# The order of block work and weight splits in the first layer's input groups

## The chip, the core and the metric

The kernel runs on one core of a Trainium2 chip. The metric is the device time of one execution in microseconds, start to end. The engines are named as in the profile: PE (matrix multiply), PEld (its weight loads), ACT (ScalarE), DVE (VectorE), POOL (GpSimd) and SP (SyncE, which issues most of the DMAs).

## What is computed

Two layers of a decoder trunk on 256 tokens of width 1024, in float32. What matters here is the start of a layer:

```python
c_act = jax.nn.silu(c)
for layer in range(2):
    mod = c_act @ w_mod[layer] + b_mod[layer]
    shift, scale, gate = jnp.split(mod, 3, axis=-1)
    hdn = rms_norm(x, norm_w[layer]) * (1.0 + scale) + shift
    q1, k1, v1, g1, q2, k2, v2, g2 = jnp.split(hdn @ w_in[layer], 8, axis=-1)
    ...  # attention of four kinds, gates, y @ w_out[layer]
    x = x + gate * y
```

`hdn` is the layer's input to the projection: x, normalised, transposed, and for each of its 1024 features multiplied by a scale and moved by a shift that come out of `w_mod`.

## The kernel before

**Precision in parts.** PE's fast format keeps fewer bits than float32, so each operand of a projection is split in two: the high part is a copy rounded to that format, the low part is the difference. A product is then three matmuls (high by high, high by low, low by high). For weights, ACT makes the high part (`split_hi`, line L478, tile `w_hi`) and DVE the low part (`split_lo`, line L751, tile `w_lo`), in pieces of 128x1024 elements, 512 KB each. For the layer's input, ACT makes `hy_hi` (L506) and DVE `hy_lo` (L805).

**Groups of the first layer's input.** The 1024 features are 8 blocks of 128, taken in four pairs p = 0 to 3 (groups 0 to 3 below). The projections K1, Q1 and V1 of layer 0 run pair by pair: for each p first K1, then Q1, then V1, each for two halves of the tokens, 6 matmuls a half. Group p needs three weight pieces, 3p (first, K1), 3p+1 (second, Q1) and 3p+2 (third, V1). In each group:
- SP issues the DMAs of four tiles of `w_mod` and the three weight pieces. All share a ring of 7 buffers (`raw`), so each issue waits until the tile that was there 7 loads ago is used up: a product (L771) or a low part (L751) of DVE.
- DVE makes four products with the conditioning (`take_mod`, L771), which give the shift and scale of two blocks, then three small operations (L779 to L781, the last one signals `ab_ok`).
- PE transposes the pair's blocks into the bank `turned` (p even) or `mixed` (p odd) well before: pairs 0 and 1 ahead of the first projection, pair 2 behind group 0's projections, pair 3 behind group 1's.
- ACT makes the two blocks `y` out of that bank with scale and shift (L502 x2, waits for `ab_ok`), then `hy_hi` (L506). DVE follows with `hy_lo` (L805).
- PE's first matmul of K1 for the pair waits for `hy_lo` (`h_ok`) and the first piece's low part; the first of Q1 for the second piece's low part, the first of V1 for the third's (`lo_done`, counted in the order of pieces). All of these matmuls are at L1082.

Each engine takes its instructions strictly in the order in which its program lists them, and that order is written out by hand. In groups 1 to 3 ACT's order is: high part of the first piece, high part of the second, the two `y`, `hy_hi`, high part of the third. DVE's is: four products, the small operations, low part of the first, low part of the second, `hy_lo`, low part of the third. Group 0 has `hy_hi` and `hy_lo` right behind the first piece's part.

**What follows.** Behind group 3 ACT splits the next pieces (12, 13, ...), squares the K1 and Q1 results (L615, tile `sq`), DVE sums the squares (L890, `n_ms`), both make the reciprocal root (L467 to L471, L756, L757), and DVE writes the normalised tile `qn` (L916), which PE transposes (L1109, `turn_norm`) in between its projections: the first of these transposes comes behind V1's first half of group 3. The transfers of later pieces and of the rest of `w_mod` go on in the same ring of 7 buffers.

Of the kernel before, what the change touches and what calls it, by code (L numbers as in the profile page):

```python
# [74 lines left out]
def split_before(n):  # L75

    i = SPLIT.index(n) - PIECES
    return SPLIT[i] if i >= 0 else None


def slot(n):
    return SPLIT.index(n) % PIECES


def split_count(n):
    return SPLIT.index(n) + 1
# [215 lines left out]
def program(nc, x, w_mod, w, a_lambda, vectors, consts, out):  # L302
    with ExitStack() as ctx:
# [107 lines left out]
        def raw_tile(key):  # L411
            if key[0] == "w" and key[1] in HELD:
                return held[HELD.index(key[1])]
            return raw[:, place[key] % RAW, :, :]

        def wait_raw(eng, key):
            if key[0] == "w" and key[1] in HELD:
                return eng.wait_ge(held_in[HELD.index(key[1])], 16)
            eng.wait_ge(raw_full[place[key] % RAW], 16 * (place[key] // RAW + 1))

        def wait_step(eng, at):
            eng.wait_ge(step_ok, at + 1)
# [39 lines left out]
        def _(act):  # L462
# [10 lines left out]
            def split_hi(n):  # L473

                wait_raw(act, ("w", n))
                if split_before(n) is not None:
                    wait_step(act, LAST[split_before(n)])
                nc.scalar.activation(w_hi[:, slot(n), :, :], raw_tile(("w", n)), ACT.Copy).then_inc(hi_done, 1)  # L478
# [11 lines left out]
            def first_blocks(p):  # L490


                split_hi(3 * p)
                if p:
                    split_hi(3 * p + 1)
                key, b = ("first", p), (turned, mixed)[p % 2]
                freed = (turn_act, mix_act)[p % 2]
                (wait_turned, wait_mixed)[p % 2](act, key)
                act.wait_ge(ab_ok, p + 1)
                for i in range(2):  # L500
                    k = 2 * p + i
                    j = nc.scalar.activation(y[:, k, :], b[:, i * S:(i + 1) * S], ACT.Identity,  # L502
                                             scale=v[:, V_A + k:V_A + k + 1], bias=v[:, V_B + k:V_B + k + 1])
                j.then_inc(freed, 1)
                act.wait_ge(freed, (turned_free, mixed_free)[p % 2](key))
                nc.scalar.activation(hy_hi[:, 2 * p:2 * p + 2, :], y[:, 2 * p:2 * p + 2, :], ACT.Copy).then_inc(h_hi_ok, 1)  # L506
                for n in range(3 * p + (2 if p else 1), 3 * p + 3):
                    split_hi(n)


# [12 lines left out]
            for t in range(2):  # L523
                nc.scalar.activation(x_diag[:, t, :], ident, ACT.Copy, scale=x_t[:, t:t + 1]).then_inc(diag_ok, 1)
            first_blocks(0)
            act.wait_ge(vec_c, 2)
            nc.scalar.activation(v[:, V_LAM + 2:V_LAM + 4], v[:, V_LAM:V_LAM + 2], ACT.Exp).then_inc(act_c, 1)
# [103 lines left out]
            for layer in range(LAYERS):  # L631
                for g in range(STEPS):
# [6 lines left out]
                    if at in H_AT:  # L639
                        first_blocks(H_AT.index(at) + 1)  # L640
# [72 lines left out]
                    for c in (G1, G2):  # L713
                        for s in range(2):
                            n = 4 * layer + 2 * (c - G1) + s
# [20 lines left out]
        def _(dve):  # L736
# [11 lines left out]
            def split_lo(n):  # L748

                dve.wait_ge(hi_done, split_count(n))  # L750
                nc.vector.tensor_tensor(w_lo[:, slot(n), :, :], raw_tile(("w", n)),  # L751
                                        w_hi[:, slot(n), :, :], ALU.subtract).then_inc(lo_done, 1)
# [10 lines left out]
            def take_mod(m):  # L763

                layer, kind, k = m
                i = mods.index(m)
                wait_raw(dve, ("mod", m))
                if i == 0:
                    dve.wait_ge(c_ok, 2)
                tile = raw_tile(("mod", m)).rearrange("p a b -> p (a b)")  # L770
                nc.vector.tensor_tensor_reduce(out=tile, in0=tile, in1=c_rows[:, :], scale=1.0, scalar=0.0,  # L771
                                               op0=ALU.mult, op1=ALU.add,
                                               accum_out=col(V_MOD + KB * (3 * layer + kind) + k)).then_inc(mod_done, 1)

            def take_scale(layer, k, n):

                b, o, m = R_BMOD + 3 * KB * layer + k, KB * layer + k, V_MOD + 3 * KB * layer + k
                dve.wait_ge(mod_done, 2 * (k + 2) if layer == 0 else 16 + 24)
                nc.vector.tensor_tensor(col(V_B + o, n), col(m, n), cols[:, b:b + n], ALU.add)  # L779
                link(nc.vector.tensor_tensor(col(V_TMP, n), col(m + KB, n), cols[:, b + KB:b + KB + n], ALU.add))  # L780
                nc.vector.scalar_tensor_tensor(out=col(V_A + o, n), in0=col(V_TMP, n), scalar=1.0,  # L781
                                               in1=col(V_NW + o, n), op0=ALU.add, op1=ALU.mult).then_inc(ab_ok, 1)
# [7 lines left out]
            def first_blocks(p):  # L790

                for m in FIRST_MODS[p][0 if p else 1:]:
                    take_mod(m)
                take_scale(0, 2 * p, 2)
                split_lo(3 * p)
                if p:
                    split_lo(3 * p + 1)
                h_lo(p + 1, slice(2 * p, 2 * p + 2), slice(0, S))
                for n in range(3 * p + (2 if p else 1), 3 * p + 3):
                    split_lo(n)  # L800

            def h_lo(n, blocks, ts):

                dve.wait_ge(h_hi_ok, n)
                nc.vector.tensor_tensor(hy_lo[:, blocks, ts], y[:, blocks, ts], hy_hi[:, blocks, ts],  # L805
                                        ALU.subtract).then_inc(h_ok, 1)
# [20 lines left out]
            dve.wait_ge(x_seed2, 1)  # L827
            refine(x_ms[:, 0:2], x_y[:, 0:2], x_t[:, 0:2]).then_inc(x_rms, 1)
            first_blocks(0)
            dve.wait_ge(lam_in, 16)  # L830
            for i in range(2):
# [134 lines left out]
            for layer in range(LAYERS):  # L966
                for g in range(STEPS + layer):
                    at = STEPS * layer + g
                    if at in H_AT:
                        first_blocks(H_AT.index(at) + 1)  # L970
# [446 lines left out]
```

## Time and profile before

| | |
|---|---|
| time, median of 3 runs | 324.5 us (324.22 to 324.6) |
| the profiled execution's own time | 324.23 us |
| its span, first to last instruction | 322.4 us |
| busy PE, DVE, ACT | 299.4, 235.2, 196.9 us (93, 73, 61% of the span) |
| HBM read | 68.95 MB |

The busy shares are averages over stages that have different limits. A row of a timeline gives the start from the span's beginning, the busy time, the engine, the line of the kernel, the tile written and those read, the shape and, in brackets, how long the engine had been idle before and what ended it. "x2" is two instructions merged into one row. Two instructions of an engine overlap a little in their busy times, so the time from one start to the next is shorter than the busy time.

### The profile page before, as it was taken

Reading aid. Unit: us, or ns where it says so; the run is one execution under the profiler, and the core shown is the slowest. Engines: PE = TensorE matmul, PEld = TensorE weight load, DVE = VectorE, ACT = ScalarE, POOL = GpSimd, SP = SyncE. Lnnn points to the kernel's source line nnn. Section 1 sums busy time; section 2 is a strip of 40 time slices with the busy share of each in tenths; the row PEclk is TensorE's granted clock in tenths of the full one; section 3 lists DMA queues with packets and bytes.
Section 4 is the critical chain, followed back from the end, with each engine's and each line's share of the span. In section 5 each row is a group of like instructions: output and inputs, shape, how many; then the busy total and the mean of one; then the engine's idle time right before and its main releaser. Section 6 shows DMA issues by size and latency. Waiting matters only on the chain.

```text
span 322.4 us, 4790 instructions
## 1 busy us (share of the span) xinstructions
PE 299.4 (93%) x1709; PEld 237.6 (74%) x1709; DVE 235.2 (73%) x480; ACT 196.9 (61%) x401; POOL 16.2 (5%) x24
## 2 busy tenths in 40 slices
PE   3498998999998999989999999999999999899995
PEld 2476876777555688886576888888987799798783
DVE  3898999998886697698957457989773547638633
ACT  3625568736745687998256446556664798959400
POOL 0000000000000942020000000000000000000000
PEclk9999999999999999999999999999999999999998
DMA  7999999495678958688752315679547148000011
GB/s 253 363 401 411 405 406 399 147 328 180 248 265 255 332 203 317 216 329 320 260 196 65 133 65 195 209 256 305 209 155 277 48 143 273 23 0 2 0 67 65
DMA packets 19879, 70.31 MB, mean 218 GB/s; under 512 B 2192, under 2 KB 2576, under 8 KB 19856
## 3 DMA queue, kind: packets, MB, share of 16 engines
q1 hardware_dynamic: 19280, 67.91, 58.4%
q0 software_dynamic: 576, 2.10, 1.7%
q8 instruction: 14, 0.23, 0.3%
q14 instruction: 9, 0.07, 0.1%
HBM read 68.95 MB, written 1.05 MB: 217 GB/s over the span
## 4 chain that ended last, share of the span: by engine, by line
PE 68%; DVE 12%; ACT 9%; DMA 5%; issue 3%; SPq 1%; ACTq 0%; DVEq 0%
PE proj L1082 46%; PE score L1082 13%; DMA raw<-in_w 5%; PE mixed L1082 5%; DVE raw L771 4%; DVE w_lo L751 3%; PE turned L1127 2%; ACT w_hi L478 2%; PE turned L1109 2%; DVE y L946 1%; DVE gt L938 1%; DVE probs L1021 1%; ACT y L502 1%; ACT gt L627 1%; SPq L449 1%
## 5 line engine op out<-in xcount | busy, mean ns | idle before, releaser
L751 DVE TENSOR_TENSOR w_lo<-raw,w_hi 128x1024 fp32r<-128x1024 f32 x68 | 82.3, 1222 | 14.1 <-ACT w_hi L478 13.6
L478 ACT ACTIVATE w_hi<-raw 128x1024 fp32r<-128x1024 f32 x68 | 70.6, 1050 | 17.8 <-DMA raw<-in_w 16.7
L1082 PE MATMUL proj<-w_hi,hy_hi 128*128 128x512 f32 x144 | 60.0, 417 | 4.8 <-DVE hy_lo L805 4.4
L771 DVE CUSTOM_DVE_ANT_0 raw<-raw,c_rows 128x1024 f32<-128x1024 f32 x48 | 59.0, 1251 | 0.0
L1082 PE MATMUL proj<-w_lo,hy_hi 128*128 128x512 f32 x144 | 56.9, 395 | 0.0
L1082 PE MATMUL proj<-w_hi,hy_lo 128*128 128x512 f32 x144 | 56.8, 394 | 0.0
L1082 PE MATMUL proj<-hy_hi,w_hi 128*128 128x256 f32 x176 | 52.5, 298 | 0.0
L1082 PE MATMUL proj<-hy_lo,w_hi 128*128 128x256 f32 x176 | 49.7, 283 | 0.0
L1082 PE MATMUL proj<-hy_hi,w_lo 128*128 128x256 f32 x176 | 49.7, 283 | 0.0
L1082 PEld LDWEIGHTS proj<-w_hi,hy_hi 128*128 128x128 f32 x144 | 27.5, 191 | 13.0 <-issue 3.9
L1082 PEld LDWEIGHTS proj<-hy_hi,w_hi 128*128 128x128 f32 x176 | 33.6, 191 | 2.1 <-issue 2.1
L1082 PEld LDWEIGHTS proj<-hy_lo,w_hi 128*128 128x128 f32 x176 | 33.6, 191 | 0.2 <-issue 0.2
L1082 PEld LDWEIGHTS proj<-hy_hi,w_lo 128*128 128x128 f32 x176 | 33.6, 191 | 0.0
L1082 PEld LDWEIGHTS proj<-w_hi,hy_lo 128*128 128x128 f32 x144 | 27.5, 191 | 6.1
L1082 PEld LDWEIGHTS proj<-w_lo,hy_hi 128*128 128x128 f32 x144 | 27.6, 191 | 5.4 <-issue 0.5
L581 ACT ACTIVATE probs<-logits,stat 128x128 f32<-128x128 f32 (+1 forms) x48 | 21.3, 446 | 6.7 <-DVE stat L853 6.7
L1082 PE MATMUL proj<-raw,y 128*128 128x512 f32 x48 | 22.4, 595 | 0.0
L548 ACT ACTIVATE probsT<-turned 128x384 f32<-128x384 f32 x20 | 9.7, 483 | 17.9 <-PE turned L1127 17.9
L890 DVE TENSOR_REDUCE n_ms<-sq 128x8 f32<-128x512 f32 (+1 forms) x13 | 9.4, 726 | 11.3 <-ACT sq L615 9.8
L1021 DVE SCALAR_TENSOR_TENSOR probs<-score,logits 128x384 f32<-128x384 f32 x8 | 4.1, 552 | 17.0 <-ACT logits L692 17.0
L1082 PE MATMUL score<-w_hi,hy_hi 128*128 128x512 f32 x40 | 16.1, 402 | 0.0
L1082 PE MATMUL score<-w_lo,hy_hi 128*128 128x512 f32 x40 | 15.6, 390 | 0.0
(147 smaller groups left out, 439.8 us busy)
## 6 DMA issues: line engine op xcount, KB each, us to landing
raw<-in_w SPq DMA_DIRECT2D x76, 512.0 KB, 4.7
raw<-in_w_mod SPq DMA_DIRECT2D x48, 512.0 KB, 5.7
xs<-in_x SPq DMA_DIRECT2D x1, 1024.0 KB, 5.2
qT<-in_w POOLq DMA_DIRECT2D x2, 512.0 KB, 6.5
kT<-in_w POOLq DMA_DIRECT2D x2, 512.0 KB, 8.4
out_x<-xs SPq DMA_DIRECT2D x4, 256.0 KB, 2.0
cst<-in_constants SPq DMA_DIRECT2D x1, 520.0 KB, 6.3
logits<-in_a_lambda SPq DMA_DIRECT2D x1, 128.0 KB, 12.1
```

Of the source, the lines that this page charges most:

```text
L449: sp.dma_start(raw_tile(key), whence.rearrange("p (k n) -> p k n", k=2)).then_inc(raw_full[i % RAW], 16)
L478: nc.scalar.activation(w_hi[:, slot(n), :, :], raw_tile(("w", n)), ACT.Copy).then_inc(hi_done, 1)
L502: j = nc.scalar.activation(y[:, k, :], b[:, i * S:(i + 1) * S], ACT.Identity, scale=v[:, V_A + k:V_A + k + 1], bias=v[:, V_B + k:V_B + k + 1])
L548: nc.scalar.activation(probsT[:, (2 * j + o) % 4, :], turned[:, 0:MAPW], ACT.Copy).then_inc(turn_act, 1)
L581: i = nc.scalar.activation(probs[:, M % 4, cs], logits[:, M % 2, cs], ACT.Exp, scale=-1.0, bias=st[:, tile:tile + 1], accum_out=st[:, 2 + ...
L751: nc.vector.tensor_tensor(w_lo[:, slot(n), :, :], raw_tile(("w", n)), w_hi[:, slot(n), :, :], ALU.subtract).then_inc(lo_done, 1)
L771: nc.vector.tensor_tensor_reduce(out=tile, in0=tile, in1=c_rows[:, :], scale=1.0, scalar=0.0, op0=ALU.mult, op1=ALU.add, accum_out=col(V_M ...
L890: nc.vector.reduce_sum(n_ms[:, n % 2, heads * s:heads * s + heads], src.rearrange("p (h d) -> p h d", h=heads), axis=AX.X).then_inc(ms_ok, 1)
L1021: nc.vector.scalar_tensor_tensor(out=probs[:, (2 * i + o) % 4, :], in0=score[o][:, 0:MAPW], scalar=0.0, in1=logits[:, o, :], op0=ALU.max, ...
L1082: return nc.tensor.matmul(o, a, b, start=start, stop=stop, skip_group_check=True)
L1109: i = nc.tensor.transpose(turned[:, b * P:(b + 1) * P], qn[:, s, b * P:(b + 1) * P], ident)
L1127: i = nc.tensor.transpose(turned[:, b * P:(b + 1) * P], probs[:, (2 * j + o) % 4, b * P:(b + 1) * P], ident)
```

## The change

The change is in two functions called `first_blocks`, one of ACT's program and one of DVE's. For the groups 1 to 3 the high part of the second piece moves on ACT from ahead of the two `y` and `hy_hi` to behind them, and the low part of the second piece moves on DVE from ahead of `hy_lo` to behind it. All four groups then have the same order. The number of instructions, the order of pieces, the order of the DMAs and PE's program stay as they are.

```diff
--- before.py
+++ after.py
@@ -491,8 +491,6 @@
 
 
                 split_hi(3 * p)
-                if p:
-                    split_hi(3 * p + 1)
                 key, b = ("first", p), (turned, mixed)[p % 2]
                 freed = (turn_act, mix_act)[p % 2]
                 (wait_turned, wait_mixed)[p % 2](act, key)
@@ -504,7 +502,7 @@
                 j.then_inc(freed, 1)
                 act.wait_ge(freed, (turned_free, mixed_free)[p % 2](key))
                 nc.scalar.activation(hy_hi[:, 2 * p:2 * p + 2, :], y[:, 2 * p:2 * p + 2, :], ACT.Copy).then_inc(h_hi_ok, 1)
-                for n in range(3 * p + (2 if p else 1), 3 * p + 3):
+                for n in range(3 * p + 1, 3 * p + 3):
                     split_hi(n)
 
 
@@ -793,10 +791,8 @@
                     take_mod(m)
                 take_scale(0, 2 * p, 2)
                 split_lo(3 * p)
-                if p:
-                    split_lo(3 * p + 1)
                 h_lo(p + 1, slice(2 * p, 2 * p + 2), slice(0, S))
-                for n in range(3 * p + (2 if p else 1), 3 * p + 3):
+                for n in range(3 * p + 1, 3 * p + 3):
                     split_lo(n)
 
             def h_lo(n, blocks, ts):
```

## Rows read from the trace of the kernel before

**Rows 1.** The page's clock row of 40 slices, and the chain that ended last

```profile
PEclk9999999999999999999999999999999999999998
...
PE 68%; DVE 12%; ACT 9%; DMA 5%; issue 3%; SPq 1%; ACTq 0%; DVEq 0%
```

**Rows 2.** PE in order of time: start, us, line, tiles, count [idle before]

```profile
28.89 0.51 PE L1082 MATMUL proj<-w_hi,hy_hi 128*128 128x512 f32 x1 [1.24 <-DVE hy_lo L805]
...
38.49 0.50 PE L1082 MATMUL proj<-w_hi,hy_hi 128*128 128x512 f32 x1 [0.21 <-DVE hy_lo L805]
...
47.64 0.50 PE L1082 MATMUL proj<-w_hi,hy_hi 128*128 128x512 f32 x1 [0.70 <-DVE hy_lo L805]
...
55.96 0.66 PE L1109 MATMUL turned<-cst,qn 128*128 128x128 f32 x4 [1.22 <-DVE qn L916]
```

**Rows 3.** The chain that ended last, 47 to 51 us: start, us, what

```profile
46.99 0.61 DVE hy_lo L805
...
47.64 3.03 PE proj L1082 x12
```

**Rows 4.** ACT in order of time, groups 2 and 3

```profile
34.83 1.06 ACT L478 ACTIVATE w_hi<-raw 128x1024 fp32r<-128x1024 f32 x1 [0.54 <-DMA raw<-in_w]
35.80 1.00 ACT L502 ACTIVATE y<-turned,v 128x256 f32<-128x256 f32 x2
36.83 0.63 ACT L506 ACTIVATE hy_hi<-y 128x512 fp32r<-128x512 f32 x1
37.37 1.04 ACT L478 ACTIVATE w_hi<-raw 128x1024 fp32r<-128x1024 f32 x1
...
43.78 1.06 ACT L478 ACTIVATE w_hi<-raw 128x1024 fp32r<-128x1024 f32 x1 [0.20 <-DMA raw<-in_w]
44.81 1.02 ACT L502 ACTIVATE y<-mixed,v 128x256 f32<-128x256 f32 x2
```

**Rows 5.** DVE in order of time, groups 1 to 3

```profile
25.29 2.51 DVE L751 TENSOR_TENSOR w_lo<-raw,w_hi 128x1024 fp32r<-128x1024 f32 x2 [0.61 <-ACT w_hi L478]
...
29.09 1.23 DVE L751 TENSOR_TENSOR w_lo<-raw,w_hi 128x1024 fp32r<-128x1024 f32 x1 [0.25 <-ACT w_hi L478]
...
35.40 0.16 DVE L781 SCALAR_TENSOR_TENSOR v<-v 128x2 f32<-128x2 f32 x1
35.48 2.35 DVE L751 TENSOR_TENSOR w_lo<-raw,w_hi 128x1024 fp32r<-128x1024 f32 x2
37.75 0.68 DVE L805 TENSOR_TENSOR hy_lo<-y,hy_hi 128x512 fp32r<-128x512 f32 x1
...
39.59 1.22 DVE L771 CUSTOM_DVE_ANT_0 raw<-raw,c_rows 128x1024 f32<-128x1024 f32 x1
...
44.56 0.16 DVE L781 SCALAR_TENSOR_TENSOR v<-v 128x2 f32<-128x2 f32 x1
```

**Rows 6.** ACT, then DVE, in order of time behind group 3

```profile
47.70 1.06 ACT L478 ACTIVATE w_hi<-raw 128x1024 fp32r<-128x1024 f32 x1 [0.25 <-DMA raw<-in_w]
48.98 1.06 ACT L478 ACTIVATE w_hi<-raw 128x1024 fp32r<-128x1024 f32 x1 [0.22 <-DMA raw<-in_w]
49.94 0.58 ACT L615 ACTIVATE sq<-proj 128x512 f32<-128x512 f32 x1
...
47.51 2.51 DVE L751 TENSOR_TENSOR w_lo<-raw,w_hi 128x1024 fp32r<-128x1024 f32 x2
50.56 0.69 DVE L890 TENSOR_REDUCE n_ms<-sq 128x8 f32<-128x512 f32 x1 [0.54 <-ACT sq L615]
...
52.29 1.46 DVE L890 TENSOR_REDUCE n_ms<-sq 128x8 f32<-128x512 f32 x2
...
55.22 1.29 DVE L916 TENSOR_TENSOR qn<-proj,n_t 128x512 f32<-128x512 f32 x2
```

**Rows 7.** SyncE's issues in order of time: start, us, count

```profile
36.72 3.30 SPq L449 DMA_DIRECT2D raw<-in_w  x3
```

**Rows 8.** Stretch, length; busy of PE, PEld, DVE, ACT, POOL; PEclk, DMA, GB/s

```profile
17.00:20.00 3.00, 3.00 (x8) 2.32 (x8) 2.97 (x7) 0.98 (x2) 0.00 (x0) 1.00 1.02 418
```

## Prediction, made before the changed kernel was run

> **What bounds the kernel now.** I read the page first (span, engine shares, the chain that ended last), then the rows of TensorE (PE) in order of time to find where it waits, and then ScalarE (ACT), VectorE (DVE) and SyncE's issues in the stretch from 24 to 56 us, where the change acts. The reader is to see in [rows 1] that PE makes 68% of the chain that ended last and that its granted clock is at the top level in all but the last slice: what delays PE for good delays the end. In [rows 2] the four waits of PE in this stretch stand: each of the groups p = 1, 2, 3 opens with the matmul of K1, which waits for hy_lo (L805), for 1.24, 0.21 and 0.70 us; the fourth, 1.22 us before the transpose at 55.96, is for qn (L916), the normalised K1. The first three are what this change can shorten, 2.15 us in all. The fourth is fed by DVE and ACT and not by the speed of PE, so it decides what of a gain or a loss is left.
>
> **The change part by part.** No instruction is added or removed. In groups 1 to 3 one ACT instruction, w_hi of the second piece (1.06 us), moves from ahead of y and hy_hi to behind them, and one DVE instruction, w_lo of the second piece (1.14 us of DVE's time: two take 2.27 in [rows 5], 35.48 to 37.75), from ahead of hy_lo to behind it. Group 0 stays. No DMA is moved in program order, but SP's issues wait for w_lo, so they move with it.
>
> The steps from one instruction to the next, from [rows 3 to 5]: the two y take 1.03 us (35.80 to 36.83); hy_hi ends 0.63 later, but the w_hi behind it starts already 0.54 after it (36.83 to 37.37); another engine follows an end by about 0.03 us; y follows the scale's end by 0.09 (44.56+0.16 to 44.81); the w_lo behind hy_lo comes 0.61 after it (the chain's 46.99, 0.61) if it is ready; PE's first matmul comes 0.74 us after hy_lo's start (37.75 to 38.49).
>
> *Group 1.* The first w_lo starts at 25.29, so its w_hi (1.06 us) ran from 24.20; the scale row stands ahead of that w_lo on DVE and is done. y starts 0.97 after w_hi's start (as 34.83 to 35.80), at 25.17, hy_hi 26.20, hy_lo 26.20+0.66 = 26.86. PE could begin at 27.6, and the transposes of group 2's blocks ahead of it in its queue end there too (28.89-1.24 = 27.65): 1.24 earlier. The second w_hi runs from 26.74 to 27.80, its w_lo from 27.83, the third w_lo from 28.97. It was 29.09, so DVE comes out 0.12 ahead.
>
> *Group 2.* DVE is 0.12 early: the scale row (L781) starts at 35.28 and ends at 35.44. y on ACT waits for it (ab_ok), not for w_hi, which was ready: it moves from 35.80 to 35.53 only. hy_hi 36.56, hy_lo 37.22, PE 37.96: 0.53 earlier than 38.49. But DVE finished the first w_lo at 36.50 and stands idle for 0.72 us, where before it worked off the second w_lo. ACT now holds the second w_hi until y and hy_hi are out: 37.10 to 38.16, although its piece landed at 34.8 [rows 4]. So its w_lo starts at 38.19, after 0.36 us more of idle DVE, the third at 39.33, and the next group's first product (L771) at 40.47 in place of 39.59 [rows 5]: DVE is 0.88 late. This is the step on which the forecast rests: w_hi of the second piece used to fill ACT while it waited for the scale, and its w_lo filled DVE while ACT made y and hy_hi. Both covers are gone.
>
> *Group 3.* All of DVE up to the scale row shifts by 0.88: it ends at 45.60 (44.72 before, with y at 44.81). y 45.69, hy_hi 46.72, hy_lo 47.38, PE 48.12 in place of 47.64: 0.48 late, since 0.88 lost meets 0.4 gained. Second w_hi 47.26 to 48.32, w_lo 48.35; third w_hi from 48.22, w_lo 49.49. The next piece's w_hi is ready to go at 49.20, the one after at 50.17, and the Square of K1 (L615) follows at 51.13 instead of 49.94 [rows 6]. The w_lo of that next piece runs from 50.62 to 51.76; Square ends at 51.71, so the sum of squares (L890) starts at about 51.76 instead of 50.56, with ACT and DVE arriving together: 1.20 late. From there to qn DVE works without a pause: 0.60 (sum), 1.13 (w_lo), 0.60+0.60 (two sums; their 1.46 before is 0.60+0.18 of waiting+0.68, the last one's busy time), 1.13 (w_lo), 0.42 (two small ones): qn at 51.76+4.48 = 56.24, against 55.22. That is 1.02 late, and the transpose on PE goes from 55.96 to 56.98. PE arrives there at 54.74+0.48 = 55.22 (55.96-1.22 is 54.74) and waits 1.76.
>
> *What lies beside.* The w_lo are late on DVE, but PE's 12 matmuls of K1 take 3.03 us [rows 3], so the second pieces' w_lo ends (29.05, 39.4 and 49.6) all come before K1 is through (30.4, 40.8, 50.9): nothing. *DMA.* The issue that waits for the second w_lo of group 2 moves from 37.9 (the middle of the three at 36.72, [rows 7]) to 39.4. Its piece landed at 43.76 [rows 4]; even if all 1.5 us are passed on that is 45.3, and it is wanted at 47.26 now. The pieces that ACT waited for at 47.70 and 48.98 [rows 6] are issued behind DVE's products, 0.88 later; passed on whole they land at 48.56 and 49.84, before 49.20 and 50.17: nothing either.
>
> *Behind 56 us.* All that follows on ACT and DVE is released by PE's steps or queued behind what is, with transfers ahead of need (w_lo, w_hi and products keep their order). I carry the 1.02 us over at full size. Bounds: below, PE's own shift at group 3, 0.48, if the norm chain absorbs the rest; above, the 1.98 us by which the third w_lo of group 3 is late (49.49 against 47.51), if none of the idle time behind it takes it up. The nearest rows, those of qn, say 1.02.
>
> **The sum.** -0.12 (group 1), +1.00 (group 2), +1.10 (group 3, to the third w_lo) make 1.98 us on DVE. Taken up by idle time that stands in [rows 6]: 0.16 inside the two w_lo from 47.51 (2.51 busy against 2.27+0.08), 0.62 from the second one's last step (48.80+1.14) to the sum at 50.56, 0.18 between the two sums. Left: 1.02 us. The profiled execution took 324.23 us (span 322.4 and 1.8 around it), giving 325.25. The runs have a median of 324.5, 0.27 higher, giving 325.5. I take 325.4.
>
> **A rule weighed: the clock.** The longest wait of PE between its projections here is 1.24 us, and the page's clock digit stays at 9 over it [rows 1, 2]. The new waits are about 1.0 us (group 2), 1.7 (group 3) and 1.76 (qn), longer than any in this stretch. At its first projections, behind longer idling, PE did 8 matmuls in 3 us [rows 8], against 12 in 3.03 us later [rows 3], though the granted clock is 1.00 in both. If it fell to that pace behind a new wait, 8 matmuls would cost 8 x (0.375-0.253) = 1.0 us, and up to 1.6 at twice the good spacing. The Trainium skill ("TensorE: Matmul & The Clock Gate", "What's actually happening") says that the full clock is released by activity and taken back after idleness; by that the waits are a risk, of 1.0 to 1.6 us on the sum, and no row of this trace shows what 1.8 us of idling does.
>
> **The rivals.**
> - *The gain comes as meant, and the norm eats it (no change).* If ACT got y out as soon as the scale is ready and its second w_hi did not hold up DVE, hy_lo would be 1.14 us earlier in groups 2 and 3 with DVE's total unchanged. qn at 55.22 hangs on DVE's and ACT's order, not on PE's start, so PE would wait 2.3 in place of 1.22 us there: 324.2 to 324.8. For: DVE's continuous rows from 30.4 to 50. Against: the second w_hi stands behind hy_hi in ACT's program.
> - *Faster.* The mechanism is PE's: DVE waited 0.54 us for Square at 50.56 [rows 6]; were that wait to go with an earlier K1, and the 0.16 ahead of it, qn would be up to 0.7 us earlier: 323.7. It decides only if DVE is not late in group 3, that is if the second w_hi's move costs less than 0.4 us a group. Against: 0.88 by the rows.
> - *Slower by the pace*: 325.3 and 1.0 to 1.6 more = 326.3 to 326.9, from the paragraph above.
> - *The same loss, smaller*: 0.48 only, if qn's chain has slack that I don't see; 324.9, within the bound of no change.
>
> **How the numbers follow.** Forecast (loss of 0.7 to 1.5) 0.66; gain eaten 0.10; smaller loss 0.10; faster 0.08; pace or a larger loss 0.06. A measurement of this kernel tells about 0.2%, 0.65 us, from no change. Slower: 0.66+0.06, less some at the edge, 0.70. Within 0.2%: 0.10+0.10+0.02 = 0.21. Faster: 0.09. The range 324.4 to 326.3 takes in both bounds of the shift (324.5+0.48 and about 324.5+1.8) and the upper half of "gain eaten"; it leaves out the faster case and the pace at its worst.
>
> **What would show it.** In the changed trace: PE's first K1 matmul at about 27.6, 38.0 and 48.1; DVE idle for about 0.7 us before hy_lo and 0.36 us before the second w_lo in group 2, the releasers being hy_hi and w_hi; the first product of group 3 at 40.5; ACT's second w_hi starting right behind hy_hi with no DMA wait; qn at 56.2 and PE's wait for it at 1.8 us. From there on every PE row about 1.0 us late. It is wrong if DVE starts the products of group 3 before 40.0, if qn stays at 55.2, or if a later wait of PE shrinks by what came in.

## The result, and the profile after

The changed kernel takes 325.26 us (median of 20 runs, 324.88 to 326.52), the kernel before 324.55 us (20 runs, 324.02 to 325.43): ratio 1.0022 with a 95% interval of 1.0014 to 1.0030, some 0.7 us slower. 325.4 had been forecast, from a loss of 1.02 us worked out on the trace. The profiled execution took 325.04 us with a span of 323.3, against 322.4 before: 0.9 more.

The page's rows that answer to [rows 1]: PE has one point less of the chain, DVE and ACT one more each. The 7 in the clock row lies at PE's first projections, at 16 to 24 us. Their matmuls are 0.43 us apart at first in the kernel before as well, where the row shows a 9, so it is no difference between the two kernels.

```profile
PEclk9979999999999999999999999999999999999999
...
PE 67%; DVE 13%; ACT 10%; DMA 5%; issue 2%; SPq 1%; ACTq 0%; DVEq 0%
```

PE in order of time, changed kernel (start, us, then the idle time before in brackets). The lines of the code are four lower than before, so L1078 is the matmul and L1105 the transpose. To be read against [rows 2]: K1 of group 1 follows the transposes without a wait, at 27.54; group 2 is 0.58 earlier, group 3 0.43 later, the K1 transpose 0.93 later.

```profile
27.54 0.50 PE L1078 MATMUL proj<-w_hi,hy_hi 128*128 128x512 f32 x1
...
37.91 0.50 PE L1078 MATMUL proj<-w_hi,hy_hi 128*128 128x512 f32 x1 [1.03 <-DVE hy_lo L801]
...
48.07 0.50 PE L1078 MATMUL proj<-w_hi,hy_hi 128*128 128x512 f32 x1 [1.69 <-DVE hy_lo L801]
...
56.89 0.66 PE L1105 MATMUL turned<-cst,qn 128*128 128x128 f32 x4 [1.69 <-DVE qn L912]
```

ACT in order of time, to be read against [rows 4]: y waits for the scale (DVE L779) where it waited for nothing, then hy_hi, and only then the second and third high parts; the second, which had waited 0.54 us for its transfer, no longer does. The last row holds four: second and third of group 3 and two of the pieces behind.

```profile
33.14 1.06 ACT L478 ACTIVATE w_hi<-raw 128x1024 fp32r<-128x1024 f32 x1 [4.48 <-DMA raw<-in_w]
35.44 1.02 ACT L500 ACTIVATE y<-turned,v 128x256 f32<-128x256 f32 x2 [1.24 <-DVE v L779]
36.50 0.63 ACT L504 ACTIVATE hy_hi<-y 128x512 fp32r<-128x512 f32 x1
37.03 1.99 ACT L478 ACTIVATE w_hi<-raw 128x1024 fp32r<-128x1024 f32 x2
...
47.19 3.89 ACT L478 ACTIVATE w_hi<-raw 128x1024 fp32r<-128x1024 f32 x4
```

DVE in order of time, against [rows 5] and [rows 6]. In [rows 5] not one row from 35.40 to 44.56 has a bracket: DVE never waited in that stretch. Here it waits 0.67 us for hy_hi and 0.25 for the second high part, and the same again in group 3. The next group's first product is at 40.38 instead of 39.59.

```profile
35.27 1.22 DVE L749 TENSOR_TENSOR w_lo<-raw,w_hi 128x1024 fp32r<-128x1024 f32 x1
37.16 0.69 DVE L801 TENSOR_TENSOR hy_lo<-y,hy_hi 128x512 fp32r<-128x512 f32 x1 [0.67 <-ACT hy_hi L504]
38.11 2.36 DVE L749 TENSOR_TENSOR w_lo<-raw,w_hi 128x1024 fp32r<-128x1024 f32 x2 [0.25 <-ACT w_hi L478]
40.38 1.22 DVE L769 CUSTOM_DVE_ANT_0 raw<-raw,c_rows 128x1024 f32<-128x1024 f32 x1
...
47.32 0.69 DVE L801 TENSOR_TENSOR hy_lo<-y,hy_hi 128x512 fp32r<-128x512 f32 x1 [0.67 <-ACT hy_hi L504]
48.27 3.50 DVE L749 TENSOR_TENSOR w_lo<-raw,w_hi 128x1024 fp32r<-128x1024 f32 x3 [0.25 <-ACT w_hi L478]
51.68 0.68 DVE L886 TENSOR_REDUCE n_ms<-sq 128x8 f32<-128x512 f32 x1
...
56.14 1.29 DVE L912 TENSOR_TENSOR qn<-proj,n_t 128x512 f32<-128x512 f32 x2
```

From the K1 transpose on, the two chains that ended last run 0.9 us apart. Their last two rows of DVE (start, us, what), before and then changed:

```profile
318.48 0.70 DVE sq L960
...
319.20 0.69 DVE xs L963
```

```profile
319.37 0.70 DVE sq L956
...
320.10 0.69 DVE xs L959
```

### The profile page after: what moved, and what is told of

Read it like the earlier page. It is cut to its first block, busy times and chain, and to the rows that moved or that the text cites. A ratio compares the mean times of both kernels' runs of the same rounds, so it can differ in the third digit from the quotient of the medians.

```text
span 323.3 us, 4790 instructions
## 1 busy us (share of the span) xinstructions
PE 298.9 (92%) x1709; PEld 237.4 (73%) x1709; DVE 235.0 (73%) x480; ACT 196.5 (61%) x401; POOL 16.2 (5%) x24
## 4 chain that ended last, share of the span: by engine, by line
PE 67%; DVE 13%; ACT 10%; DMA 5%; issue 2%; SPq 1%; ACTq 0%; DVEq 0%
PE proj L1078 45%; PE score L1078 13%; DMA raw<-in_w 5%; PE mixed L1078 5%; DVE w_lo L749 4%; DVE raw L769 4%; PE turned L1123 2%; ACT w_hi L478 2%; PE turned L1105 2%; ACT y L500 1%; DVE y L942 1%; DVE gt L934 1%; DVE probs L1017 1%; SPq L449 1%; ACT gt L625 1%
## 5 line engine op out<-in xcount | busy, mean ns | idle before, releaser
L1078 PE MATMUL proj<-w_hi,hy_hi 128*128 128x512 f32 x144 | 59.8, 416 | 5.6 <-DVE hy_lo L801 5.3
L1078 PE MATMUL proj<-w_hi,hy_lo 128*128 128x512 f32 x144 | 57.0, 396 | 0.0
L1078 PE MATMUL proj<-w_lo,hy_hi 128*128 128x512 f32 x144 | 56.8, 394 | 0.0
L1078 PE MATMUL proj<-hy_hi,w_hi 128*128 128x256 f32 x176 | 52.5, 298 | 0.0
L1078 PE MATMUL proj<-hy_lo,w_hi 128*128 128x256 f32 x176 | 49.7, 282 | 0.0
L1078 PE MATMUL proj<-hy_hi,w_lo 128*128 128x256 f32 x176 | 49.7, 282 | 0.0
L1078 PEld LDWEIGHTS proj<-w_hi,hy_hi 128*128 128x128 f32 x144 | 27.5, 191 | 13.5 <-issue 4.1
L1078 PEld LDWEIGHTS proj<-hy_hi,w_hi 128*128 128x128 f32 x176 | 33.5, 191 | 2.1 <-issue 2.1
L1078 PEld LDWEIGHTS proj<-hy_lo,w_hi 128*128 128x128 f32 x176 | 33.6, 191 | 0.2 <-issue 0.2
L1078 PEld LDWEIGHTS proj<-hy_hi,w_lo 128*128 128x128 f32 x176 | 33.5, 191 | 0.0
L1078 PEld LDWEIGHTS proj<-w_hi,hy_lo 128*128 128x128 f32 x144 | 27.3, 190 | 6.1
L1078 PEld LDWEIGHTS proj<-w_lo,hy_hi 128*128 128x128 f32 x144 | 27.6, 191 | 5.5 <-issue 0.5
L1078 PE MATMUL proj<-raw,y 128*128 128x512 f32 x48 | 22.4, 595 | 0.0
L1078 PE MATMUL score<-w_hi,hy_hi 128*128 128x512 f32 x40 | 16.1, 402 | 0.0
L1078 PE MATMUL score<-w_lo,hy_hi 128*128 128x512 f32 x40 | 15.6, 390 | 0.0
```

Source lines behind the costliest of these rows:

```text
L1078: return nc.tensor.matmul(o, a, b, start=start, stop=stop, skip_group_check=True)
```

## The experiments

Each run is compared with runs of the kernel before on the same chip; its median there is named where it is used. The ratio stands with its 95% interval. Where a diff says "group g", the old order is kept in the groups left out, by the condition on p in both functions. The profiled execution of a kernel is one of its runs, so shifts of its start between kernels (some tenths of a us) are in its absolute times. The distance from PE's first matmul of group 3 to the K1 transpose is free of the start, and is used below. It is 8.32 us before (47.64 to 55.96) and 8.82 changed. It still varies a little: among kernels that keep the old order and the old place of the low parts from group 3 on, and whose clock did not fall there, it is 8.32 to 8.47 us.

### One group at a time

```diff
-                if p:
+                if p > 1:          # group 1 alone; "p in (1, 3)": group 2 alone; "p in (1, 2)": group 3 alone
```

> The new order in group 1 alone; groups 2 and 3 keep the order of before, on both engines. My theory (what counts is when DVE and ACT reach the sums of squares behind group 3): DVE comes out of group 1 about 0.1 to 0.2 us ahead, and loses that again where it waits for the high part of the next piece (DMA-bound at 47.7) and for Square. qn stays at 55.2, PE only waits longer there: time as before, change between -0.2 and +0.1 us. Rival, each group costs the same share of the whole loss of 0.7 us: +0.24 us.

> The new order in group 2 alone. My theory: DVE loses 1.0 us in group 2 (0.7 idle before hy_lo, 0.3 before the second low part), so group 3 begins 1.0 late and PE's first matmul there too (48.6). With K1 and Q1 late by 1.0 on PE, Square of Q1 and the sum behind it are late by as much, qn comes at 56.2 and the time is +0.8 to +1.0 us: this group alone costs as much as the whole change. Rival, equal shares: +0.24 us. Rival, the idle time of 0.96 us behind group 3 takes it up: +0.0 to +0.2 us.

> The new order in group 3 alone. My theory: PE's first matmul of group 3 is 0.4 us earlier (47.2), DVE is 1.1 us late at the third low part, but the idle time in front of the sums (0.16, 0.62 and part of the 0.18) takes up nearly all of it: qn at 55.3 to 55.4, time +0.1 to +0.2 us. Rival, equal shares: +0.24 us. Rival, the loss of a group goes through to the end: +1.1 us.

| new order in | ratio | interval | median, before's is 324.71 |
|---|---|---|---|
| group 1 | 0.9999 | 0.9987 to 1.0012 | 324.5 |
| group 2 | 1.0041 | 1.0026 to 1.0056 | 326.13 |
| group 3 | 1.0001 | 0.9992 to 1.0010 | 324.65 |

Groups 1 and 3 cost nothing that can be told. Equal shares (0.24 us, a ratio of 1.0007) are ruled out by group 2, not by groups 1 and 3, whose intervals take in 1.0007. A loss that goes through wherever it arises, 1.1 us in group 3, is ruled out by group 3. In the run of group 1 PE's first matmul of group 3 came at 47.53, 0.11 earlier, and the K1 transpose at 55.97 all the same: PE waited longer there, as the theory says. Group 2 alone carries the loss, by the median twice that of the whole change (1.4 against 0.7 us); the forecast of 0.8 to 1.0 was exceeded by about 0.4. The fastest execution with it is 1.0 us above the fastest of before (325.09 against 324.06), so the excess lies in the slower ones. Its profiled execution (327.07 us, the slowest of 12) shows one way. PE in order of time, then two stretches (length; busy of PE, PEld, DVE, ACT, POOL; granted clock, DMA share, GB/s):

```profile
48.85 0.50 PE L1082 MATMUL proj<-w_hi,hy_hi 128*128 128x512 f32 x1 [2.10 <-DVE hy_lo L805]
...
50.75 0.63 PE L1082 MATMUL proj<-w_hi,hy_hi 128*128 128x512 f32 x1
51.17 0.63 PE L1082 MATMUL proj<-w_lo,hy_hi 128*128 128x512 f32 x1
```

```profile
50.00:52.00 2.00, 2.00 (x6) 1.55 (x5) 1.22 (x1) 1.78 (x3) 0.00 (x0) 0.50 1.02 414
52.00:54.00 2.00, 2.00 (x8) 1.56 (x7) 1.58 (x2) 0.89 (x3) 0.00 (x0) 0.68 1.03 410
```

Behind a wait of 2.10 us the granted clock fell to 0.50, the 1.2 GHz level, and matmuls came 0.42 us apart instead of 0.23. K1 was through late, the second Square waited 1.11 us for PE, and the distance to the K1 transpose was 9.91 us instead of 8.32: 1.6 us. The twelve runs fall into five at 325.1 to 325.6 and seven at 326.1 to 327.1. That the seven had the low clock ahead of the sums is likely but not shown. Only one was profiled, and the mean granted clock of each execution does not settle it: it is 0.989 or 0.990 in three of the seven and in none of the five, but 1.000 in one of the seven.

### Groups 1 and 2

```diff
-                if p:
+                if p > 2:
```

> The new order in groups 1 and 2, group 3 as before. My theory: DVE is 0.9 us late into group 3, where nothing pulls hy_lo forward, so PE's first matmul there is at 48.5, behind a wait of 2.1 us. qn 0.9 late, and as in the run of group 2 alone the clock falls behind this wait in about half the executions, for 1.2 us more: +0.9 us in the fastest executions, +1.3 to +1.6 in the median, more than the whole change (+0.7), though it is a part of it. Rival, if the new order in group 3 costs time by itself: less than +0.7 us.

Measured 1.0022 (1.0009 to 1.0034), median 325.3 against 324.49: +0.8 us, the same as the whole change. The fastest executions are 0.7 us apart (324.77 against 324.03), where 0.9 was expected. The clock's share, expected in half the executions, did not come: no run was above 326. In its profiled execution PE waited 2.05 us ahead of group 3 and the granted clock stayed at 1.00; the distance was 8.47 us. So the new order in group 3 neither costs nor saves anything that can be told, with group 2's or without. And nearly the same wait, 2.05 us here and 2.10 with group 2 alone, left the clock up in one execution and not in the other.

### One engine at a time

ACT's order new, DVE's old, and the other way round (the two hunks of the change, one each).

> ACT's new order in groups 1 to 3, DVE's order of before (first low part, second low part, hy_lo). My theory: DVE's second low part now waits for a high part that ACT makes only behind y and hy_hi, and hy_lo waits behind it. From the scale's end the second low part starts after 2.75 us, hy_lo after 3.9, PE after 4.6 instead of 2.9: DVE loses 0.5 us in group 1, 1.6 in group 2, and PE's first matmul of group 3 is at about 51.4 instead of 47.6; little of that is taken up: time +3.2 to +3.8 us. Rival, the loss of the change comes from DVE's order alone and ACT's is harmless: no change.

> DVE's new order in groups 1 to 3, ACT's order of before (both high parts, then y and hy_hi). My theory: DVE idles from the end of the first low part until hy_hi in every group, and in group 1, where y now waits for the second piece's high part (DMA-bound at 25.5), longest: DVE 0.8 us late after group 1, 1.4 after group 2, PE's first matmul of group 3 at 48.7 instead of 47.6, qn 1.2 late: +1.1 to +1.3 us, and 1.2 more in executions where the clock falls. Rival, that the loss comes from ACT's late second high part alone: no change.

ACT alone: 1.0140 (1.0121 to 1.0158), 329.43 against 324.71, +4.7 us, where 3.2 to 3.8 was expected. DVE alone: 1.0039 (1.0023 to 1.0056), 325.9 against 324.49, +1.4. Each half of the change alone is slower than the kernel before. ACT's is far slower than the whole change; DVE's is so by the median, but the intervals overlap. PE in order of time with ACT's order alone; 51.4 was expected for the third K1 start:

```profile
29.39 0.50 PE L1080 MATMUL proj<-w_hi,hy_hi 128*128 128x512 f32 x1 [1.70 <-DVE hy_lo L803]
...
40.35 0.50 PE L1080 MATMUL proj<-w_hi,hy_hi 128*128 128x512 f32 x1 [1.61 <-DVE hy_lo L803]
...
51.13 0.50 PE L1080 MATMUL proj<-w_hi,hy_hi 128*128 128x512 f32 x1 [2.32 <-DVE hy_lo L803]
...
52.27 0.63 PE L1080 MATMUL proj<-w_hi,hy_hi 128*128 128x512 f32 x1
...
61.04 0.66 PE L1107 MATMUL turned<-cst,qn 128*128 128x128 f32 x4 [1.19 <-DVE qn L914]
```

A stretch of it (length; busy of PE; granted clock, DMA share, GB/s):

```profile
52.00:54.00 2.00, 2.00 (x7) 0.50 1.07 412
```

The 3.5 us up to 51.13 (47.64 before) are the stall, as forecast. The rest is the clock again (0.50 at 52 to 54 us), behind a wait of 2.32 us, with the same distance of 9.91 us: 3.5+1.6 = 5.1 us, the difference of the two spans. The fastest of the four executions was 3.8 us above the median of before and has a mean granted clock of 1.00, the other three 0.99; this fits a stall of the size expected and a clock that made the excess, though only one was profiled. With DVE's order alone, 1.4 us is a little above the 1.1 to 1.3 expected of executions without a low clock; two of the ten are near 327 us. The profiled one (327.0 us) had the low clock in group 1, behind a wait of 1.98 us. Two stretches of it:

```profile
28.00:30.00 2.00, 0.22 (x1) 0.22 (x2) 0.97 (x2) 1.92 (x3) 0.00 (x0) 1.00 1.03 408
...
32.00:34.00 2.00, 2.00 (x6) 1.52 (x6) 1.97 (x4) 0.00 (x0) 0.00 (x0) 0.50 0.96 332
```

### Is the idle time a hole, and does DVE have one before the change?

```diff
                 split_lo(3 * p)
+                if p > 1:
+                    nc.vector.tensor_tensor(gt[:, 0, :], c_rows[:, 0:CH], c_rows[:, CH:2 * CH], ALU.subtract)
```

> The changed kernel with one subtraction of 128x512 more on DVE (about 0.6 us, its result is not used) between the first low part and hy_lo in groups 2 and 3, where the changed kernel's DVE stands idle for 0.67 us each. My theory that this idle time is a hole that nothing else bounds: time as the changed kernel's, within 0.15 us, hy_lo at the same places. Rival, DVE's total work sets the end of this stretch: +1.2 us against the changed kernel.

> The kernel before with the same subtraction at the same place, between the first and the second low part in groups 2 and 3. There DVE has no hole: my theory gives 0.6 us of delay in each, PE's first matmul of group 3 at 48.8, Square of Q1 and qn 1.1 to 1.2 late: +1.1 to +1.2 us by the median of before; where PE's clock falls behind the longer wait ahead of group 3 (about 1.9 us), as in the run of group 2 alone, another 1.2. Rival: no change, if the idle time of 0.96 us behind group 3 takes it up.

On the same chip, before at 324.39: the changed kernel with the two subtractions 325.47 (1.0026, 1.0016 to 1.0037), against its own 1.0022 (1.0014 to 1.0030), no difference that can be told (0.1 us by the ratios, 0.4 by the medians). The kernel before with them took 325.56 (1.0023, 1.0010 to 1.0035): 0.8 us by the ratio, 1.2 by the medians. DVE in order of time, the changed kernel with the subtraction; it lies where the 0.67 us of idle were, and hy_lo stays (47.32 without it):

```profile
46.56 0.68 DVE L795 TENSOR_TENSOR gt<-c_rows 128x512 f32<-128x512 f32 x1
47.31 0.69 DVE L803 TENSOR_TENSOR hy_lo<-y,hy_hi 128x512 fp32r<-128x512 f32 x1
```

The traces tell it more sharply than the timed runs. From the first low part of group 2 to hy_lo of group 3 DVE takes 12.05 us in the changed kernel without the subtractions (35.27 to 47.32) and 12.05 with them (35.26 to 47.31). In the kernel before it takes 11.42 (35.48 to 46.90) and 12.53 (35.69 to 48.22), without a wait in either. So work worth 1.2 us of DVE is free in this stretch after the change, and 1.1 us of it is paid for before it. That is the lost cover, measured by itself.

### Does qn decide? The low parts behind group 3

```diff
 def lo_at(n):
-    return hi_at(n) + 1
+    return 25 if n in (14, 15) else hi_at(n) + 1
```

> The kernel before, with the low parts (DVE) of pieces 14 and 15 moved from steps 21 and 23 to step 25, behind both norms; their high parts stay. My theory, that qn of K1 hangs on DVE's order behind group 3 and PE waits 1.22 us for it: without a low part of 1.13 us between the sums and qn, qn comes at 54.3 in place of 55.2 (held then by ACT's seed, ready at 53.8), PE's transpose at 55.0, and everything behind it 0.9 us earlier: 323.6 to 323.8 by the median of before, -0.8 to -1.0 us. Rival, the wait for qn is covered by later ones: no change. Rival, K2's steps 28 and 30 now wait for the two low parts: up to +1 us.

> The changed kernel with the same two low parts at step 25. My theory: qn of K1 goes from 56.1 to 55.4, since ACT's seed is ready at 54.9; PE then waits about 0.9 us there. Against the changed kernel -0.7 to -0.9 us, against the kernel before -0.1 to +0.1 us. If the loss of the change were in the blocks' order as such and not in when qn comes, this would be slower than before by 0.7 us all the same.

Before with this: 0.9987 (0.9975 to 1.0000), 324.3 against 324.39. The changed kernel with it: 1.0026 (1.0016 to 1.0036), as slow as without. Both expectations missed: gains of 0.8 to 1.0 and of 0.7 to 0.9 us were expected. The first step came as said. The distance from group 3 to the K1 transpose shrank from 8.32 to 7.29 us and from 8.82 to 8.06, and PE's wait for qn from 1.22 to 0.18 us. But DVE now had three low parts in one piece behind the second norm, came to the scores' logits 1.2 us later behind the K1 transpose (its idle time there had been 0.71 us, the two low parts need 2.3), and PE met a wait that was not there before. PE in order of time, the kernel before with both low parts at step 25; without them this row stands at 84.43 and has no wait:

```profile
55.96 0.66 PE L1109 MATMUL turned<-cst,qn 128*128 128x128 f32 x4 [0.18 <-DVE qn L916]
...
85.05 0.63 PE L1109 MATMUL turned<-cst,qn 128*128 128x128 f32 x4 [0.46 <-ACT kT L537]
```

The two rows are 29.09 us apart, 28.47 in the kernel before: 0.62 us given back. That leaves 0.4 of the 1.0 won, and the timed runs show 0.4 by the ratio (0.0 to 0.8) and 0.1 by the medians. In the changed kernel the same was given back: 29.09 us (56.35 to 85.44) against 28.46 (56.89 to 85.35), 0.63 of the 0.76 won, and the timed runs show nothing left. The fault was to put more work into a stretch than the engine has idle time in it. Between the two norms DVE had idled 1.53 us in this run. Hence:

```diff
-    return hi_at(n) + 1
+    return {14: 23, 15: 25}.get(n, hi_at(n) + 1)
```

> The kernel before with the low part of piece 14 at step 23 (behind qn of K1, where DVE idled 1.5 us when both were later) and that of piece 15 at step 25. What was seen with both at step 25: PE's K1 transpose came 1.0 us earlier after the start of group 3, but DVE then had three low parts in a row behind the second norm and reached the logits 1.1 us late, and 0.6 us was given back at 84 us. My theory: with one of the two in DVE's idle time the logits are not late; qn of K1 0.9 us earlier, that of Q1 0.5 us: -0.4 to -0.6 us by the median of before. Rival: it is given back as before, -0.1 us.

> The same, with the new order in group 1 as well, which brings PE's first matmul of group 3 forward by 0.1 us. By my theory PE's arrival, not qn, now bounds the K1 transpose, so this 0.1 us counts, where it was lost in the run of group 1 alone: -0.5 to -0.7 us by the median of before, the fastest kernel here. Rival: no more than the other.

Measured 0.9964 (0.9952 to 0.9977), median 323.46 against 324.49, and with group 1's new order 0.9961 (0.9945 to 0.9978), 323.39. Both beat the kernel before and the changed one, and by more than was expected (0.4 to 0.6 and 0.5 to 0.7 us); the second adds nothing that can be told. PE in order of time, the first of the two, then the second. The profiled execution of the first was its slowest (324.4), so the distance counts: 7.72 us instead of 8.32, and 7.41 in the second.

```profile
48.41 0.50 PE L1082 MATMUL proj<-w_hi,hy_hi 128*128 128x512 f32 x1 [0.94 <-DVE hy_lo L805]
...
56.13 0.66 PE L1109 MATMUL turned<-cst,qn 128*128 128x128 f32 x4 [0.58 <-DVE qn L916]
...
84.59 0.60 PE L1109 MATMUL turned<-cst,qn 128*128 128x128 f32 x4
```

```profile
48.63 0.50 PE L1082 MATMUL proj<-w_hi,hy_hi 128*128 128x512 f32 x1 [0.91 <-DVE hy_lo L805]
...
56.04 0.66 PE L1109 MATMUL turned<-cst,qn 128*128 128x128 f32 x4 [0.28 <-DVE qn L916]
```

28.46 us lie between the last two rows of the first, and 28.46 in the second too (56.04 to 84.50), so nothing is given back at 85 us. The profiles account for 0.6 and 0.9 us; the timed gains are 1.0 and 1.1 by the medians. Most of the difference between the two distances is a transfer. In the first kernel's execution ACT waited 0.61 us for the piece behind group 3 (0.30 in the second, 0.25 in the kernel before), and the sums of squares started 3.40 us behind the third low part (3.10, 3.05). That wait lies ahead of the work that was moved, so it belongs to this execution and not to the edit.

## Why the prediction was right

- *Group 1 gains PE 1.2 us and DVE 0.1.* PE's K1 went from 28.89 to 27.54 (1.35 us), and DVE's next product came 0.2 us earlier. Alone it changed nothing in the time, as a gain ahead of the wait for qn should.
- *Group 2 loses DVE its two covers*, forecast as 0.72 and 0.36 us of idle time and a first product at 40.47. It was 0.67, 0.25 and 40.38. The step is shown two ways: group 2 alone and groups 1 and 2 are as slow as the whole change or slower, and added work in the hole is free there while it is paid for in the kernel before. That ACT's order alone is far worse shows only that DVE's low part must move with the high part that it waits for.
- *Group 3: PE 0.48 late, qn 1.02 late.* 0.43 and 0.92. The idle time in front of the sums took up the rest, as said: group 3's order alone costs nothing that can be told.
- *DMA: nothing.* The issue behind group 2's second low part came at 39.36 instead of 37.86 (39.4 was forecast). The transfers thinned out, 263 GB/s at 40 to 44 us instead of 403, but ACT's high parts behind y in group 3 and the two behind them (47.19, x4) ran with no wait for a transfer.
- *Behind 56 us the loss is carried over whole.* The two chains stay 0.89 to 0.93 us apart to the last row. The 1.98 us bound was far off, the 0.48 bound too. The stated range does not quite take in that upper bound, although the prediction says so: 324.5+1.98 is 326.5, and the range ends at 326.3.
- *The pace rival* (PE slow behind a longer wait) did not decide here: in the profiled execution waits of 1.03, 1.69 and 1.69 us left the clock at 1.00 and the matmuls 0.23 us apart. The other 19 executions have no trace; only two of them are above 326 us. It is real in kernels next to this one, at the upper figure given, 1.6 us.
- *The size.* qn came 0.92 us later in the trace, where the forecast sum was 1.02; the excess lies in the two steps from one engine to the next (0.67 for 0.72, 0.25 for 0.36). The changed kernel's trace was 0.08 us late already at DVE's first products (19.63 against 19.55), ahead of anything that was moved, so 0.8 of the 0.9 is the change's. The timed medians differ by 0.71.
- *What the forecast took as given.* That DVE never waits in the old order holds for the execution that it was read from, not for all. In the old order y stands behind the second piece's high part, and so behind its transfer. In the execution with the low parts at steps 23 and 25 and group 1's new order, that high part of group 2 began at 35.82 instead of 34.83, and DVE waited 0.39, 0.34 and 0.25 us in group 2, as much as in the new order. Of the seven traces with the old order in group 2, three show such waits (0.25, 0.5 and 1.0 us in all). So the loss is largest in executions where this transfer lands early. How much of the timed medians that makes was not measured.

The chances given for "within 0.2%" add up to 0.22 and not to 0.21, which changes nothing. One statement behind the forecast needs a limit. "qn decides" holds for losses and for gains ahead of it; it does not follow that an earlier qn is worth its full size, since the run with both low parts later had it and kept 0.4 us of the 1.0 by its rows.

## What to carry to other kernels

When an instruction is moved behind another on an engine that works in order, ask what filled the time it leaves: here a weight split covered the latency of scale, y and hy_hi on two engines at once, and moving it to where it is needed opened 0.7 and 0.3 us of idle time in a stretch where DVE had not waited. The first matmul of a group coming earlier is worth only what the last wait behind it lets through. Find the wait that ends last in the whole stage (here a normalised tile that PE transposes), and put movable work into a measured gap of the engine that feeds it, not just later.

## What the hardware showed beyond that

How long PE waits does not tell alone whether its clock falls. It stayed at 1.00 behind waits of 1.69 us (changed kernel), 1.98 (DVE alone, ahead of the K1 transpose) and 2.05 (groups 1 and 2). It fell to the lower level behind 1.98 (DVE alone, group 1), 2.10 (group 2 alone), 2.32 (ACT alone) and 2.46 us (group 3 alone, group 1). PE's first projections show the same: behind a wait of 2.04 us in both, the matmuls stayed 0.23 us apart in the changed kernel with the subtraction, and went to 0.43 us under a granted clock of 0.50 with the low parts at steps 23 and 25. From PE's first projections on, no slower matmul was seen in any of the traces behind a wait of 1.73 us or less. Ahead of the sums behind group 3 a fall cost 1.4 to 1.6 us. In group 1 of the run of group 3 alone it cost nothing that shows, since PE then had no wait left ahead of groups 2 and 3.

The clock's column can miss such a stretch. At PE's first projections the matmuls are 0.43 us apart in the kernel before too (8 in 3 us, [rows 8]), under a granted clock shown as 1.00. So the spacing of the rows tells more than the column.
